# Moving three norms out of a feed-forward network's last block and into the projections behind it

## What was changed

Half 0 of the projections needs the norms of tiles 0 and 1 only. The last block of stage 0 now threads just these two norms between its products; the norms of tiles 2, 3 and 4 are laid, with a looser step order (`mix_norm_order`), over q, k, v and pooling of half 0, which are themselves woven into one stretch. So that this is free of conflicts, the buffers of half 0 (QT, KT, VB, MRG) move from the space of tiles 2 and 3 into that of tiles 0 and 1, and those of half 1 the other way. The reciprocal root stays in the PSUM bank of the statistics: one bank at a time holds it, and three instead of four serve the down products of the first and the last block of stage 0. Norms of stage 1 scale a tile in place, once it is stored to memory. All scalings go to VectorE (GpSimd did every fourth in most norms), all squares of stage 1 to GpSimd (ScalarE did half), and the pooling sums of half 0 from VectorE to GpSimd.

```diff
-NORMS += [Norm(t, 0, t, "pppppppa", "vvvp", "a") for t in (2, 3, 4)]
-NORMS += [Norm(5 + t, 1, t, "pa", "vvvp", "a") for t in range(5)]
-NORMS += [Norm(10 + t, 2, t, "pa", "v" if t < 2 else "vvvp", "a") for t in range(4)]
+NORMS += [Norm(t, 0, t, "pppppppa", "v", "a") for t in (2, 3, 4)]
+NORMS += [Norm(5 + t, 1, t, "p", "v", "a", bufs=0) for t in range(5)]
+NORMS += [Norm(10 + t, 2, t, "pa", "v", "a") for t in range(4)]
...
+def mix_norm_order(o, nm, stat_banks):
+    i = nm.i
+    for c in range(8):
+        o.put("sq", i, c)
+        yield 1
+    for _ in range(5):
+        yield 1
+    o.put("stat", i, bank=stat_banks.next())
+    for _ in range(2):
+        yield 1
+    o.put("rstd", i)
+    for _ in range(3):
+        yield 1
+    for c in range(11):
+        if c < 8:
+            o.put("sc", i, c)
+            yield 1
+        if c >= 3:
+            o.put("mod", i, c - 3)
+            yield 1
+
+MIX_NORM_STEPS = 34
...
 # ff_order
+        down = rings["DN3"] if b == 0 or which == 0 and last else rings["DN"]
...
-                o.put("dn", which, prev[0], tiles[prev[1]], m, bank=rings["DN"].next())
+                o.put("dn", which, prev[0], tiles[prev[1]], m, bank=down.next())
...
-            side.append((prev[1], norm_order(o, NORMS[5 + t], rings["B"], gap=4)))
+            if t < 2:
+                side.append((prev[1], mix_norm_order(o, NORMS[5 + t], rings["N"])))
...
 # make_order
+             "N": Ring([4]), "DN3": Ring([5, 6, 7])}
...
-    while left and left[0][0] <= 2:
-        run_all(left.pop(0)[1])
-    d1, s1 = Ring([0, 1, 2, 3, 4, 5]), Ring([6, 7])
-    weave(qk_order(o, 0, "q", d1, s1), 16.0, chain(*[g for _t, g in left]), 40.0)
-    weave(chain(qk_order(o, 0, "k", d1, s1), v_order(o, 0, d1)), 30.0, p_order(o, 0, d1, False), 21.0)
+    for _t, g in left:
+        run_all(g)
+    d1, s1, n1 = Ring([0, 1, 2, 3, 4]), Ring([6, 7]), Ring([5])
+    products = weave_gen(chain(qk_order(o, 0, "q", d1, s1), qk_order(o, 0, "k", d1, s1)), 32.0,
+                         chain(v_order(o, 0, d1), p_order(o, 0, d1, False)), 35.0)
+    weave(products, 67.0, chain(*[mix_norm_order(o, NORMS[5 + t], n1) for t in (2, 3, 4)]),
+          3.0 * MIX_NORM_STEPS)
...
 # scale_ready
+            if NORMS[i].bufs == 0 and NORMS[i].tile < 4:
+                q.wait_ge(spilled[NORMS[i].tile], 16)
...
 # stat, on TensorE
-                take_bank(b, sig["ln"], after("rstd", i))
+                take_bank(b, *SC_AT[i, 7])
...
 # rstd, on ScalarE
-                e.activation(out=r, in_=bank_ap(BANK["stat", i])[:, 0:n], func=AF.Ln, bias=EPSC,
+                e.activation(out=rstd_ap(i), in_=rstd_ap(i), func=AF.Ln, bias=EPSC,
                              scale=1.0).then_inc(sig["ln"], 1)
                 q.wait_ge(sig["ln"], i + 1)
-                e.activation(out=r, in_=r, func=AF.Exp, scale=-0.5).then_inc(sig["rstd"], 1)
+                e.activation(out=rstd_ap(i), in_=rstd_ap(i), func=AF.Exp, scale=-0.5).then_inc(sig["rstd"], 1)
...
 # psum, on GpSimd for both halves (half 0 was on VectorE)
+                pp, ta, tb, lp = PP[half], PSA[half], PSB[half], PLEN[half][1] + 16
                 if lvl == 0:
-                    q.wait_ge(sig["dt"], 4 + g)
-                    q.wait_ge(sig["pph"], 2 + g)
-                    q.wait_ge(sig["pp"], after("p", 1, g, 1))
+                    q.wait_ge(sig["dt"], 4 * half + g)
+                    if half == 0:
+                        q.wait_ge(sig["dn"], after("dn", 0, NBLK - 1, 4, 7))
+                    else:
+                        normed(q, norm_of(1, 4))
+                    q.wait_ge(sig["pph"], 2 + g if half else 1)
+                    q.wait_ge(sig["pp"], after("p", half, g, 1))
```

More of the change, by code:

```diff
@@ L303, in gate_up @@
             if riders:
-                o.put(*o.rider[gu], bank=rings["DN"].next())
+                o.put(*o.rider[gu], bank=down.next())
                 if jj == 1:
@@ L311, in ff_order @@
             if first and step + 1 < ntt:
-                run_all(norm_order(o, NORMS[step + 1], rings["B"]))
+                run_all(norm_order(o, NORMS[step + 1], rings["N"]))
             if first and step == 1:
@@ L483, in make_order @@
     ada_order(o, range(0, 4), bank)
-    o.put("stat", 0, bank=rings["B"].next())
+    o.put("stat", 0, bank=rings["N"].next())
     ada_order(o, range(4, 8), bank)
@@ L557 @@
     "consts condb qg "
-    "sq_a sq_p sq_v stat ln rstd sc_v sc_p xn_a xn_v "
+    "sq_a sq_p sq_v stat ln rstd sc_v xn_a xn_v "
     "ada adap mod der gate up sil hb dn y "
@@ L666, in build_program @@
         SIL = mem(oF + 4096, 4096, F32, "p (s t) -> p s t", s=2)
[L668 to L676, removed]
+        QT = (mem(oX[0], 8192, BF16, "p (h t) -> p h t", h=4), mem(oS, 8192, BF16, "p (h t) -> p h t", h=4))
+        KT = (mem(oX[0] + 8192, 8192, BF16, "p (h t) -> p h t", h=4),
+              mem(oX[2], 10240, BF16, "p (h t) -> p h t", h=4))
+        VB = (mem(oX[1], 8448, BF16, "p (i h f) -> p i h f", i=8, h=4),
+              mem(oX[3], 10560, BF16, "p (i h f) -> p i h f", i=10, h=4))
+        KCT = mem(oX[3] + 11616, 4096, BF16, "p (h t) -> p h t", h=4)
+        VC = mem(oX[2] + 10240, 4224, BF16, "p (i h f) -> p i h f", i=4, h=4)
+        RC = mem(oX[3] + 10560, 32, F32, "p (s c) -> p s c", s=2)
+        ON = mem(oX[3] + 10592, 1024, BF16, "p (s t) -> p s t", s=2)
         YT = mem(oYT, 8192, BF16, "p (g t) -> p g t", g=4)
@@ L686, in build_program @@
         SG = mem(oF, 8192, F32, "p (s t) -> p s t", s=4)
-        MRG = ([mem(oX[2] + 8192 + 2048 * j, 2048, BF16) for j in range(4)]
-               + [mem(oX[3] + 2048 * j, 2048, BF16) for j in range(4)],
+        MRG = ([mem(oX[0] + 8192 + 2048 * j, 2048, BF16) for j in range(4)]
+               + [mem(oX[1] + 2048 * j, 2048, BF16) for j in range(4)],
                [mem(oG + 2048 * j, 2048, BF16) for j in range(8)])
@@ L695, in build_program, with rstd_ap @@
             nb = ns * (ls + 16) * 4
-            o_b = oF if half == 0 else oX[3] + 8192
-            o_dt = ([oX[3] + 8448, oX[3] + 10496] if half == 0
+            o_p, o_a, o_b = (oS, oTB, oTB + nb) if half == 0 else (oXH, oRS, oX[1] + 8192)
+            o_dt = ([oX[1] + 8448, oX[1] + 10496] if half == 0
                     else [oXH + nb, oXH + nb + 2048, o_b + nb, oRS + nb])
-            PP.append(mem(oXH, nb, F32, "p (s l) -> p s l", s=ns))
-            PSA.append(mem(oRS, nb, F32, "p (s l) -> p s l", s=ns))
+            PP.append(mem(o_p, nb, F32, "p (s l) -> p s l", s=ns))
+            PSA.append(mem(o_a, nb, F32, "p (s l) -> p s l", s=ns))
             PSB.append(mem(o_b, nb, F32, "p (s l) -> p s l", s=ns))
             DT.append([mem(x, 2048, BF16) for x in o_dt])
+        def rstd_ap(i):
+            return bank_ap(BANK["stat", i])[:, 0:TT_ALL[NORMS[i].tile][1]]
         def bank_ap(b):
@@ L708, in pair_ap, with xtile, xview @@
             return psum_t[:, b * 512:(b + 2) * 512].rearrange("p (h n) -> p h n", h=2)[:, :, 0:n]
-        def xview(c, t):
-            n = TT_ALL[t][1]
-            return XT[t][:, c, :] if t < 4 else XH[:, c, 0:n]
+        def xtile(t, stage):
+            return XH if t == 4 else XT[(t + 2) % 4 if stage == 2 else t]
+        def xview(c, t, stage):
+            return xtile(t, stage)[:, c, 0:TT_ALL[t][1]]
         def xnview(c, t):
@@ L716, in xnview, with scaled @@
             return XN[:, c, t0:t0 + n]
+        def scaled(i, c):
+            nm = NORMS[i]
+            if nm.bufs == 0:
+                return xview(c, nm.tile, nm.stage)
+            return TB[nm.bufs][:, c % nm.bufs, 0:TT_ALL[nm.tile][1]]
         SQ_AT, SC_AT, MOD_AT, PS_AT, ADA_AT = {}, {}, {}, {}, {}
@@ L826, in scale_ready @@
         def scale_ready(q, i, c):
-            if NORMS[i].bufs == 2 and c >= 2:
+            if NORMS[i].bufs == 0 and NORMS[i].tile < 4:
+                q.wait_ge(spilled[NORMS[i].tile], 16)
+            elif NORMS[i].bufs == 2 and c >= 2:
                 q.wait_ge(*MOD_AT[i, c - 2])
-            elif NORMS[i].bufs == 2 and i >= 2:
+            elif NORMS[i].bufs == 2 and NORMS[i - 1].bufs == 2:
                 q.wait_ge(*MOD_AT[i - 1, c + 6])
@@ L1122, in sq @@
                 tile_ready(q, i, c)
-                e.activation(out=xnview(c, t), in_=xview(c, t), func=AF.Square).then_inc(sig["sq_a"], 1)
+                e.activation(out=xnview(c, t), in_=xview(c, t, NORMS[i].stage), func=AF.Square).then_inc(sig["sq_a"], 1)
             def rstd(i):
[L1126 to L1130, removed]
                 q.wait_ge(sig["consts"], 2)
                 q.wait_ge(sig["stat"], i + 1)
-                e.activation(out=r, in_=bank_ap(BANK["stat", i])[:, 0:n], func=AF.Ln, bias=EPSC,
+                e.activation(out=rstd_ap(i), in_=rstd_ap(i), func=AF.Ln, bias=EPSC,
                              scale=1.0).then_inc(sig["ln"], 1)
                 q.wait_ge(sig["ln"], i + 1)
-                e.activation(out=r, in_=r, func=AF.Exp, scale=-0.5).then_inc(sig["rstd"], 1)
```

(61 more changed lines are left out.)

40 lines of the change are left out of this document (12 added, 28 removed).

## The computation

```python
def trunk_layer(x, mod, lp, k_ctx=None, v_ctx=None):
    sh1, sc1, g1, sh2, sc2, g2, sh3, sc3, g3 = mod
    h = modulate(rms_norm(x, lp['g_ff1']), sh1, sc1)
    x = x + 0.5 * g1 * swiglu(h, lp['w_ff1_in'], lp['w_ff1_out'])

    h = modulate(rms_norm(x, lp['g_mix']), sh2, sc2)
    proj = h @ lp['w_in']                     # p | q | k | v | gates
    ...                                       # q, k: rms_norm per head
    a = pool_mixer(p, lp['w_pool'], lp['pool_scale']) @ lp['w_br_pool']
    att = ...                                 # context or neighbourhood attention
    merged = gates[:, :, 0] * a + gates[:, :, 1] * (att @ lp['w_br_att'])
    x = x + g2 * (merged @ lp['w_out'])

    h = modulate(rms_norm(x, lp['g_ff2']), sh3, sc3)
    return x + 0.5 * g3 * swiglu(h, lp['w_ff2_in'], lp['w_ff2_out']), k, v

# rms_norm: x * rsqrt(mean(x*x) + EPS) * g;  modulate: h * (1 + scale) + shift
# pool_mixer: per group of 128 channels a centred mean over 2, 4, 8 or 16 tokens,
# minus the token, then a 128 x 128 product
```

## The kernel as it stood

| what | value |
|---|---|
| median of 3 runs | 1619.88 us (1619.43 to 1619.92) |
| the profiled execution's own time | 1620.03 us |
| span of its slowest core (core 5) | 1618.5 us (cores: 1613.5 to 1618.5) |
| TensorE (PE) busy | 1479.9 us, 91% of the span |
| VectorE (DVE) busy | 942.3 us, 58% |
| ScalarE (ACT) busy | 492.7 us, 30% |
| GpSimd (POOL) busy | 181.7 us, 11% |

### Its profile

One profiled execution on the slowest core, in us unless ns is written; L12 is line 12 of the kernel. 1 busy time (PEld: TensorE's weight loads), 2 busy tenths in 40 slices (PEclk: granted clock), 3 DMA queues, 4 the chain that ended last, 5 costly groups with the idle time before them and its releaser, 6 DMA issues.

```text
span 1618.5 us, 25417 instructions; the slowest of 8 cores (1613.5 to 1618.5 us)
## 1 busy us (share of the span) xinstructions
PE 1479.9 (91%) x8548; PEld 696.4 (43%) x8548; DVE 942.3 (58%) x1660; ACT 492.7 (30%) x739; POOL 181.7 (11%) x253
## 2 busy tenths in 40 slices
PE   1679999999999995698889998999899999999998
PEld 1224554455554442243444444444344444444443
DVE  2256666566666664465546554455466666666666
ACT  1552111111111125755646775054521111111110
POOL 2141000000000012300001220121200000000000
PEclk9889999999999997799999999999999999999999
DMA  9943333443333132456225555464322222122105
GB/s 169 241 91 57 66 66 57 69 71 66 66 66 57 36 92 104 91 130 147 48 60 141 128 141 163 78 157 78 53 40 40 39 40 40 35 34 37 26 1 208
DMA packets 35787, 134.69 MB, mean 83 GB/s; under 512 B 5072, under 2 KB 5200, under 8 KB 33616
## 3 DMA queue, kind: packets, MB, share of 16 engines
q0 software_dynamic: 22560, 79.88, 29.1%
q1 hardware_dynamic: 13104, 53.18, 9.9%
HBM read 191.95 MB, written 20.97 MB: 132 GB/s over the span
## 4 chain that ended last, share of the span: by engine, by line
PE 82%; ACT 4%; DMA 4%; issue 4%; DVE 4%; POOL 1%; DVEq 0%; ACTq 0%; POOLq 0%; SPq 0%
PE ps L852 49%; PE ps L912 19%; PE ps L1101 3%; DMA arena<-wts 3%; PE ps L1090 3%; PE ps L944 2%; PE ps L889 2%; PE ps L1059 1%; ACT arena L1145 1%; PE ps L1036 1%; DMA arena<-xin 1%; DVE arena L1326 1%; DVE arena L1263 1%; POOL arena L1559 1%; ACT arena L1173 0%
## 5 line engine op out<-in xcount | busy, mean ns | idle before, releaser
L852 PE MATMUL ps<-arena 128*128 128x512 bf16 (+1 forms) x4096 | 925.0, 374 | 20.7 <-DMA arena<-wts 6.1
L852 PEld LDWEIGHTS ps<-arena 128*128 128x128 bf16 x4096 | 397.4, 99 | 461.8 <-issue 52.9
L1326 DVE SCALAR_TENSOR_TENSOR arena<-ps,arena 128x512 f32<-128x512 f32 (+1 forms) x792 | 515.8, 713 | 7.2 <-PE ps L912 6.7
L912 PE MATMUL ps<-arena 128*128 128x512 bf16 (+1 forms) x1584 | 364.0, 370 | 29.6 <-DVE arena L1326 17.2
L1156 ACT ACTIVATE arena<-ps 128x512 f32<-128x512 f32 (+1 forms) x198 | 113.4, 573 | 810.6 <-PE ps L852 810.5
L1318 DVE TENSOR_TENSOR arena<-arena,ps 128x512 bf16<-128x512 f32 (+1 forms) x198 | 130.3, 658 | 371.6 <-PE ps L852 345.2
L912 PEld LDWEIGHTS ps<-arena 128*128 128x128 bf16 x1584 | 153.3, 98 | 206.5 <-issue 57.6
L1544 POOL DMA_DIRECT2D arena<-wts x150 | 80.2, 537 | 1117.3 <-PE ps L852 572.2
L1145 ACT ACTIVATE arena<-arena 128x512 bf16<-128x512 f32 (+1 forms) x108 | 80.3, 776 | 43.3 <-DVE arena L1263 23.0
L1263 DVE TENSOR_TENSOR arena<-arena 128x512 f32<-128x512 f32 (+1 forms) x92 | 60.9, 683 | 53.0 <-ACT arena L1136 37.1
L1221 ACT ACTIVATE arena<-ps 128x1024 bf16<-128x1024 f32 (+2 forms) x96 | 76.5, 830 | 15.6 <-PE ps L1036 15.4
(11 more groups left out here) (94 smaller groups left out, 692.1 us busy)
## 6 DMA issues: line engine op xcount, KB each, us to landing
arena<-wts POOLq DMA_DIRECT2D x150, 512.0 KB, 6.5
arena<-xin SPq DMA_DIRECT2D x8, 1024.0 KB, 14.0
xspill<-arena SPq DMA_DIRECT2D x4, 2048.0 KB, 6.5
arena<-xspill SPq DMA_DIRECT2D x4, 2048.0 KB, 14.3
yoT<-arena SPq DMA_DIRECT2D x32, 256.0 KB, 2.2
arena<-ebias SPq DMA_DIRECT2D x12, 640.0 KB, 6.2
arena<-ebias SPq DMA_DIRECT2D x8, 768.0 KB, 4.5
nkT<-arena SPq DMA_DIRECT2D x8, 256.0 KB, 5.0
```

What stands on the lines that cost most here:

```text
L852: mm = e.matmul(bank_ap(b)[:, 0:n], lhsT=w[:, kc, cs], rhs=xnview(kc, t), start=kc == 0, stop=kc == 7)
L912: mm = e.matmul(bank_ap(bk)[:, 0:n], lhsT=w[:, jj, m * 128:(m + 1) * 128], rhs=HB[:, HB_TURN[which, b, t] % 2, jj, 0:n], start=jj == 0, st ...
L1326: e.scalar_tensor_tensor(out=xview(m, t), in0=bank_ap(BANK["dn", which, b, t, m])[:, 0:n], scalar=DER[:, 6 * which + 2, m, cond:cond + 1], ...
```

## On the chip

Slower: a run takes 0.81% more time than it did.

| | before | after |
|---|---|---|
| median | 1619.9 us | 1633.5 us |
| the profiled execution | 1620.0 us | 1632.6 us |
| its slowest core (core 5 in both) | 1618.5 us | 1631.1 us |
| TensorE busy | 1479.9 us | 1481.0 us |
| VectorE busy | 942.3 us | 940.5 us |

The ratio after to before is 1.0081 (95% interval 1.0067 to 1.0096): slower, by 0.8%, or 13.6 us between the medians.

A forecast was written before the change was run, and what follows sets the result against it. The bound was taken to be the hand-over from the first feed-forward network to the projections. A 41.5 us ceiling less 8 us in the projections, start zero, gave 33 us less: 1587 us, range 1574 to 1604.

The forecast's parts named there:

- The gain in the tail: End of the first feed-forward network: expected to run nearly full at full clock, returning most of 41.5 us.
- its ceiling: From 590 to 680 us: 30.6 us of idle time plus 10.9 us of lost clock, 41.5 us in all.
- The start counts as zero, within 3 us: Kernel start: scalings moving from GpSimd to VectorE and one bank holding rstd were to cost nothing, within 3 us.
- The projections cost TensorE about 8 us: Projections of half 0: serial chains, with about 45 us of GpSimd work in 65 to 70, cost TensorE about 8 us.
- GpSimd's slower and ordered pooling sums: Projections of half 0: ten sums at about 2.05 us instead of 1.28, queued with squares, lengthen each group's chain.
- The chain that the prediction priced: End of the projections: the last pooling group, with four additions, as the main part of about 8 us lost.
- The rival way to the other side: Projections: GpSimd's ordered squares and sums delay TensorE at every group, over 45 us longer, about 1632 us; slower 0.08.

## Afterwards

### Why the prediction was wrong

The kernel was forecast at 1587 us and took 1633.5 us, 0.8% slower than the 1619.9 us before. Three stretches are meant below, each as the median of the eight cores: the start (from the first product to the second block of weights of the first feed-forward network), the tail (from the end of that network's ninth block to its last down product) and the projections of half 0, the context (from there to their last pooling product). The main cause: what the move of three norms won in the tail (24.0 us) was spent twice, 13.4 us in the start and 21.0 us in the projections. The first loss comes mostly from one PSUM bank that the reciprocal root now holds: 9.1 us came back with that bank. The second comes from a ring of banks for the products that had shrunk from six to five (7.8 us came back with the sixth) and from weights of v that land late, together with casts on VectorE that stood still while GpSimd squared (11.5 us came back with both mended).

- **The gain in the tail was right in kind and too large in size.** The prediction took 41.5 us, idle time plus lost clock from 590 to 680 us, as its ceiling, and counted it as won. Of these, 7.5 us lay behind the last down product (from 661.5 us on, TensorE busy 13.4 of 18.5 us at a granted clock of 0.82). And the tail does not run full after the change either: from 590 us to its end at 655.6 us TensorE is busy 56.3 of 65.6 us at 0.90, which leaves 15.0 us of idle time and lost clock. The tail took 147.7 us before and 123.7 us after: 24.0 us.

- **"The start counts as zero, within 3 us" failed.** This is one of the two steps that turned the sign. The start took 148.0 us instead of 134.6. The root stays in a statistics bank until the eighth scaling, so three banks, not four, serve the down products of the first block; the fourth down product waited up to 8.8 us, and the gate and up products behind it in TensorE's order waited too. With the root in SBUF and four banks again, the start took 138.9 us and the kernel 1624 to 1628 us. The 4.3 us that remain go with another wait, behind the scalings of the first norm threaded there: 4.3 us on every core before, 8.1 to 12.4 us with the root in SBUF. There both inputs of the scalings lay in SBUF, and eight of them took 9.6 to 13.9 us beside GpSimd's squares, against 5.4 us with the root in PSUM. The prediction named the bank and the moved scalings, and priced neither.

- **"The projections cost TensorE about 8 us" failed**: they took 101.9 us instead of 80.9. The culprit that the prediction named, GpSimd's slower and ordered pooling sums, was the wrong one. With the sums back on VectorE the stretch took 113.9 us and the kernel 1642.9 us: at about 2.0 us each on GpSimd against 1.28 on VectorE they still saved 12 us. VectorE's queue is the one that empties banks: TensorE's waits on its k normalization grew from 12.2 to 17.7 us. The chain that the prediction priced, that of the last group, hardly changed: the last pooling product waited 5.1 us for it, against 4.6 before. The ring of banks, the order of the weights and the blocked casts had no term in the sum.

- **What did cost the 21 us was shown by two small edits.** With six banks instead of five for the products, the stretch took 94.1 us: with five, a product wanted a bank whose k normalization could start only after the statistics product just ahead of it in TensorE's order, five times, for 12.2 us in all. With the weights of v loaded ahead of p's and the casts of v reading PSUM, it took 90.4 us. Early weights alone gained only 1.1 us, because the casts, then reading SBUF, took 13.3 us for two beside sixteen squares on GpSimd, and the q normalization behind them held TensorE for 7.9 us: two waits that had covered each other. With both edits the stretch took 80.9 us, as before the change, and the kernel 1609 us, 0.66% faster than the kernel before (0.45 to 0.88%). So the move can pay, once what it collides with is out of the way.

- **The rival way to the other side** was put at 1632 us. That this is near the measured time is luck: it had the projections over 45 us longer through GpSimd's order; they were 21 us longer through banks, late weights and blocked casts, and the rest came from the start. Its chance (0.08) was too small.

What stays open: why TensorE still idled in the tail, where down products waited 9.8 us for evictions with three banks (four were not tried in that block); why the rest of the kernel was 2 to 3 us shorter in the runs with six banks; what the mended start and the mended projections give together; and whether casts from PSUM would shorten the kernel before as well. No run shows these.

### What to carry to other kernels

Count PSUM banks as a resource of every stage in which they are shared: a bank that is held for one chain longer cost some 9 us here in a stage that had been counted as zero. When work moves into a stretch, look up in what order its weights arrive and what else stands in the queue of the engine that frees banks. Before an elementwise job goes to GpSimd, look at which of VectorE's instructions in that stretch read SBUF only; a source in PSUM, which took 0.69 us against 0.42 us undisturbed, was the cheaper one there.

### What the runs showed of the hardware

Beside back-to-back squares on GpSimd, casts on VectorE from SBUF to SBUF stood still: with early weights of v, a cast took 13.0 us on every core instead of 0.42, and ended only when GpSimd's run of squares did. Products of two SBUF inputs were held too, less evenly: with the root in SBUF, one scaling took 7.8 us on one core and one 4.8 us on another instead of 0.69, but on the other six cores scalings and squares took turns, at 1.5 us each instead of 0.69 and 1.03. Casts that read PSUM (0.69 us) and scalings with one input in PSUM (0.69 us) ran on beside such squares. The Trainium skill, page "SBUF — State Buffer", section "Who interferes with whom", calls the port pair that VectorE and GpSimd share an exclusive lock, taken for a whole instruction, and names casts (in the modes that use both ports) and two-input products from SBUF among what contends for it. The traces agree on who blocks whom, and the turns on six cores fit an instruction's length. The cast shows more than one instruction's wait, however: VectorE was held for thirteen squares of 1.0 us in a row, until GpSimd's run ended. Why it got no turn is not shown.
